# A hybrid decoder layer: zero products ahead of the first matmul, loads in quarters, one division for two heads, 410-column pieces, PSUM banks from 0

## The chip, the cores and the metric

One Trainium2 chip, eight NeuronCores (cores 0 to 3 are one die, 4 to 7 the other), one program on all eight. Each core takes 2,048 of the 16,384 tokens and nothing is exchanged between cores. The metric is the device time of one execution in microseconds, that of the slowest core. The time before is 931.87 us, the median of three runs (931.48 to 932.05).

## The reference

For x of 16384 x 1024 in float32:

```
q,k,v,g_att,h,B,C,g_conv,logits = split(x @ w_in)        # 1024 -> 10752 columns
group g (dilation d = 1, 4, 16), 8 heads of 64: token t attends t, t-d, ..., t-128d
att  = sum_g exp-weights(g) @ v(g), over the common sum z of all three groups
yB   = (att * silu(g_att)) @ w_att_out
yA   = (B * causal_conv3(C * h)) * silu(g_conv) @ w_conv_out
out  = (sigmoid(gA) * yA + sigmoid(gB) * yB) @ w_o
result = LayerNorm(2**0.25 * x + out) * ln_g + ln_b
```

The mixing weights of the three groups are their softmax denominators, so the sum over groups of U = P @ V is divided once by the sum z of all rows of P. The kernel keeps a column block of ones beside V, so that one product gives U in 64 partitions and z in the other 64.

## The kernel before

A small scheduler (`Sched`) takes operations in program order; each engine runs its own in that order, and waits are derived from what an operation reads and writes and from PSUM banks. TensorE's order is thus written out by hand in `build`. x lies transposed in SBUF as bf16: `xO` the core's own 2,048 tokens in four pieces of 512, `xH` the 2,048 before them (the halo). POOL issues the casting loads: weights (`load_next`, five slots of 512 KB, one unit each) and x (`load_x`). The order at the start is: V weight of group 1; piece 0 of `xO` in two halves (four of the eight k each); q/k weight of step 0; V weight of group 0; piece 1 in halves; pieces 2 and 3; V weight of group 2; halo piece 3; masks; a q/k weight; halo pieces 2, 1, 0.

Stages on TensorE:

1. *Start* (lines 745 to 768): per own piece w the V blocks of group 1, one K and one Q job of step 0, two V pairs of group 0; then the V jobs of group 2 and what needs the halo. A V pair is 16 matmuls of 256 columns, a K or Q job 8 of 512 (`proj`, L434). `Proj.matmuls(half)` multiplies one half of k as it lands.
2. *Twelve attention steps* (`step`), a head pair hp and a group ui each, in four quarters jj: `qk` (scores, L633), `softmax` (ACT exponential L639, DVE mask L648), fill jobs of the following step, then `pv` (L661) for the two heads, evicted on DVE: copied into `Uacc` for the first group (L680), added for the others (L682). After the third group `invert` (ACT: Ln in place L690, Exp of minus it into `rz` L692, per head) and `divide` (DVE: `rz` times the gate L698, then U times that L702, per head) are deferred into the next quarter, between the fill jobs. In this stage the fill jobs and `pv` rotate over banks 4 to 7, the scores use 0 to 3. Step 0's first fill job is the K job on halo piece 0. Steps 2 and 8 have only 9 fill jobs (2, 2, 3, 2), steps 3 and 9 have 12 (3 each), all K and Q jobs.
3. *Convolution* (`hc_jobs`, `sb_jobs`): for each of eight channel groups two matmul groups of 2 columns (the two tokens before the core's own, `xP`), four h and four C jobs of 512 columns, product in `chS`; then silu gate and B jobs. The first two groups are fill jobs of step 11.
4. *Merge* and *output* stages: gates, `w_conv_out`, `w_att_out`, then projection and LayerNorm per 128 tokens.

## Time and profile before

| | |
|---|---|
| profiled execution | 932.53 us |
| its span, core 0 (slowest) | 931.0 us |
| other cores | 929.3 to 930.3 us |
| TensorE matmul busy | 895.5 us, 96% |
| VectorE (DVE) busy | 464.9 us, 50% |
| ScalarE (ACT) busy | 371.3 us, 40% |
| GpSimd (POOL) busy | 74.1 us, 8% |
| granted TensorE clock, core 0 | 0.997 of full |
| share of the chain that ended last | PE 92%, ACT 2%, issue 2%, DMA 1%, DVE 1% |

The span runs from a core's first to its last instruction; the time of an execution is a little longer than the longest span. Busy shares are averages over stages with different limits; the chain says whose work each moment of the span waited for.

### The profile page before, as it was taken

How to read it: one execution, taken by the hardware profiler on the slowest of the kernel's cores; microseconds unless marked ns; L12 is line 12 of the kernel's file. 1: busy time of each engine (PE TensorE's matmuls, PEld its weight loads, DVE VectorE, ACT ScalarE, POOL GpSimd, SP SyncE). 2: the span in 40 equal slices, each digit the busy share in tenths (PEclk: the TensorE clock that was granted, in tenths of full speed). 3: DMA queues.
4: the chain of work that ended last, by engine and by line, in shares of the span. 5: the costliest groups of instructions: out<-in, count | busy, mean ns of one | idle time of the engine just before them, and what ended most of it. 6: DMA issues, size and time to landing. Idle time of an engine off the chain costs nothing.

```text
span 931.0 us, 15584 instructions; the slowest of 8 cores (929.3 to 931.0 us)
## 1 busy us (share of the span) xinstructions
PE 895.5 (96%) x5814; PEld 501.5 (54%) x5904; DVE 464.9 (50%) x670; ACT 371.3 (40%) x546; POOL 74.1 (8%) x86
## 2 busy tenths in 40 slices
PE   4999999999999999999999999999999999999995
PEld 2786765558585876455544444444444444444442
DVE  3233446645465544754575455544833333333686
ACT  0103348752556235856652222222322222222575
POOL 5000000000000000000000000000000000000266
PEclk9999999999999999999999999999999999999998
DMA  9996112111200212111222122112195222200384
GB/s 127 159 162 97 24 24 35 24 24 24 47 13 1 47 24 35 24 23 24 47 43 48 26 43 46 26 38 40 24 200 156 37 38 40 40 1 1 104 282 181
DMA packets 21674, 55.83 MB, mean 60 GB/s; under 512 B 1760, under 2 KB 9952, under 8 KB 21216
## 3 DMA queue, kind: packets, MB, share of 16 engines
q0 software_dynamic: 16560, 36.97, 25.1%
q1 hardware_dynamic: 4752, 17.33, 5.4%
q8 instruction: 49, 0.80, 0.4%
q10 hardware_dynamic: 288, 0.52, 0.1%
q14 instruction: 25, 0.20, 0.1%
HBM read 83.39 MB, written 8.39 MB: 99 GB/s over the span
## 4 chain that ended last, share of the span: by engine, by line
PE 92%; ACT 2%; issue 2%; DMA 1%; DVE 1%; POOL 0%; DVEq 0%; ACTq 0%; POOLq 0%
PE pp L434 85%; PE pp L661 4%; PE pp L633 3%; DMA xO<-xo 1%; ACT PT L639 1%; ACT Uacc L690 1%; DVE ys L854 0%; ACT rz L692 0%; DVE PT L648 0%; DVE ob L892 0%; ACT junk L871 0%; ACT KT L499 0%; DVE Uacc L680 0%; DVE sd L861 0%; DVE ob L912 0%
## 5 line engine op out<-in xcount | busy, mean ns | idle before, releaser
L434 PE MATMUL pp<-xO,wr 128*128 128x512 bf16 x2363 | 530.3, 379 | 5.5 <-issue 2.2
L434 PEld LDWEIGHTS pp<-xO,wr 128*128 128x128 bf16 x2432 | 234.9, 98 | 280.2 <-issue 3.2
L639 ACT ACTIVATE PT<-pp 128x1024 bf16<-128x1024 f32 x96 | 93.1, 1021 | 96.1 <-PE pp L633 96.0
L434 PE MATMUL pp<-wr,xO 128*128 128x256 bf16 x768 | 89.1, 277 | 13.9 <-DMA xO<-xo 12.8
L479 DVE CAST V<-pp 128x512 bf16<-128x512 f32 (+1 forms) x74 | 48.4, 655 | 90.2 <-PE pp L434 90.1
L434 PEld LDWEIGHTS pp<-wr,xO 128*128 128x128 bf16 x768 | 81.3, 120 | 20.8 <-issue 15.0
L345 POOL DMA_DIRECT2D wr<-ws x54 | 28.8, 534 | 754.5 <-PE pp L434 596.3
L682 DVE TENSOR_TENSOR Uacc<-Uacc,pp 128x512 f32<-128x512 f32 x64 | 53.4, 871 | 66.4 <-PE pp L661 62.8
L827 DVE TENSOR_TENSOR mS<-pp,gcS 128x512 f32<-128x512 f32 x32 | 22.1, 692 | 116.8 <-PE pp L434 116.8
L648 DVE TENSOR_TENSOR PT<-PT,mk_bf 128x1024 bf16<-128x1024 bf16 x96 | 65.3, 691 | 24.5 <-ACT PT L639 22.1
L499 ACT ACTIVATE KT<-pp 128x512 bf16<-128x512 f32 x72 | 40.9, 582 | 76.9 <-PE pp L434 76.8
L820 ACT ACTIVATE gcS<-pp,cst_sb 128x512 f32<-128x512 f32 x32 | 22.0, 687 | 112.6 <-PE pp L434 112.6
L434 PE MATMUL pp<-uT,wr 128*128 128x512 bf16 x251 | 60.0, 379 | 0.3
L586 DVE SCALAR_TENSOR_TENSOR acc<-chS,cst_sb,acc 128x512 f32<-128x512 f32 x64 | 48.1, 751 | 21.7 <-ACT acc L583 17.9
L661 PE MATMUL pp<-PT,V 128*128 128x128 bf16 x768 | 52.0, 219 | 4.0 <-ACT KT L499 3.3
L434 PE MATMUL pp<-wo,mT 128*128 128x512 bf16 x251 | 55.1, 379 | 0.4 <-DVE mS L827 0.2
L661 PEld LDWEIGHTS pp<-PT,V 128*128 128x128 bf16 x768 | 46.9, 98 | 14.7 <-issue 6.3
L569 DVE TENSOR_TENSOR chS<-pp,hS 128x512 f32<-128x512 f32 x32 | 22.1, 691 | 63.5 <-PE pp L434 63.5
L680 DVE COPY Uacc<-pp 128x512 f32<-128x512 f32 x32 | 32.2, 1085 | 37.7 <-PE pp L661 37.7
L581 ACT ACTIVATE sg<-pp 128x512 f32<-128x512 f32 x32 | 19.1, 597 | 71.0 <-PE pp L434 68.5
L564 ACT ACTIVATE hS<-pp 128x512 f32<-128x512 f32 x32 | 19.1, 598 | 62.4 <-PE pp L434 58.6
L906 POOL TENSOR_TENSOR ob<-ob,gb_sb 128x1024 f32<-128x1024 f32 x15 | 35.3, 2360 | 96.3 <-ACT ob L904 96.3
(58 smaller groups left out, 660.7 us busy)
## 6 DMA issues: line engine op xcount, KB each, us to landing
wr<-ws POOLq DMA_DIRECT2D x42, 512.0 KB, 6.0
xt<-xtok SPq DMA_DIRECT2D x16, 512.0 KB, 6.9
out<-ob SPq DMA_DIRECT2D x15, 512.0 KB, 3.0
xH<-xh POOLq DMA_DIRECT2D x4, 1024.0 KB, 57.4
wr<-ws POOLq DMA_DIRECT2D x8, 384.0 KB, 5.9
xO<-xo POOLq DMA_DIRECT2D x4, 512.0 KB, 17.1
xO<-xo POOLq DMA_DIRECT2D x2, 1024.0 KB, 33.5
wo<-wo POOLq DMA_DIRECT2D x2, 1024.0 KB, 20.7
```

Source lines behind the costliest of these rows:

```text
L345: S.add("pool", lambda e: [e.dma_start(out=wr[i][:, 0:n], in_=ws_d[UIDX[u]][:, 0:n])], writes=[("wr", i)], dma=f"wr{i}")
L434: inst = e.matmul(ps[bank][:, c0:c0 + n], lhs[k], rhs[k], start=(k == 0), stop=(k == len(lhs) - 1))
L479: S.add("dve", lambda e: e.tensor_copy(out=o_ap, in_=i_ap), reads=[("Vone", g)], writes=[("V", g, blk) for blk in blocks], banks=[b])
L499: S.add("act", lambda e: e.activation(out=o_ap, in_=i_ap, func=AF.Copy), writes=[("KT", s % 2, ti)], banks=[b])
L586: S.add("dve", lambda e, o=o, wt=wt: e.scalar_tensor_tensor(out=acc[i][:, :], in0=ch[:, d0 - o:d0 - o + 512], scalar=wt, in1=acc[i][:, :], ...
L633: inst = e.matmul(pp[h][:, i0 * 128:(i0 + cnt) * 128], KT[buf][hs, ko:ko + 128], QT[buf][hs, q * 128:(q + cnt) * 128], start=True, stop=True)
L639: S.add("act", lambda e: e.activation(out=PT[h][:, :], in_=pp[h][:, :], func=AF.Exp), writes=[("PT", h)], banks=[2 * h, 2 * h + 1])
L648: S.add("dve", lambda e: e.tensor_tensor(out=p_ap, in0=p_ap, in1=m_ap, op=ALU.mult), reads=["mk", ("PT", h)], writes=[("PT", h)])
L661: inst = e.matmul(ps[ub][:, c0:c0 + 128], V[g][:, vo:vo + 128], PT[h][:, i * 128:(i + 1) * 128], start=(i % 2 == 0), stop=(i % 2 == 1))
L680: S.add("dve", lambda e: e.tensor_copy(out=o_ap, in_=i_ap), writes=allu, banks=[ub])
L682: S.add("dve", lambda e: e.tensor_tensor(out=o_ap, in0=o_ap, in1=i_ap, op=ALU.add), reads=allu, writes=allu if d > 1 else [("Uacc", h, m)] ...
L906: S.add("pool", lambda e: e.tensor_tensor(out=ob[io][:, :], in0=ob[io][:, :], in1=gb[:, DM:2 * DM], op=ALU.add), reads=halves("ob", io, 0, ...
```

## The change

- Before anything else DVE clears 512 columns of `QT`, and TensorE multiplies them 26 times into bank 7; nothing reads the result.
- Own x is loaded in 16 quarters of a piece (two k each). The V weight of group 0 is loaded after all of own x, and its jobs run after the four pieces; per piece, V, K and Q jobs multiply quarter by quarter.
- In steps of the third group z and U of both heads are summed into one 128-partition tensor each (`rz`, `Uf`): `zadd` at once, `uadd` in the next quarter around the masks. Then one Ln, one Exp, one product with the gate and one with U.
- Channel groups 2 to 7 of the convolution compute their 2,050 columns in five pieces of 410, for which `xP` and `xO` lie side by side in one tensor `xC`; the two-column groups are gone there. Groups 0 and 1 stay.
- After step 11 the bank rotation starts at 0 instead of 4; the copies of gain and shift into PSUM wait for the same engine's last use of the banks too.

```diff
+        xC = at("xC", o_x, [128, 8, TOK + 32], BF16)
+        xOk, xP = xC[:, :, 32:TOK + 32], xC[:, :, 30:32]
...
+        XPARTS = 4
...
+        for w in range(4):
+            for q in range(XPARTS):
+                if w == 0 and q % 2 == 0:
+                    load_next()
+                load_x(True, w, q)
         load_next()
-        load_x(True, 0, 0)
-        load_x(True, 0, 1)
-        load_next()
-        load_next()
-        load_x(True, 1, 0)
-        load_x(True, 1, 1)
-        load_x(True, 2)
-        load_x(True, 3)
         load_next()
         load_x(False, 3)
...
+        S.add("dve", lambda e: e.memset(QT[0][:, 0:512], 0.0), writes=[("QT", 0, 0)])
...
+            def piece(i):
+                c0, n = 410 * i, 410
+                w = [("xO", w) for w in range(4) if c0 - 2 < 512 * w + 512 and c0 + n - 2 > 512 * w]
+                return xC[:, :, 30 + c0:30 + c0 + n], c0, n, w + ([] if i else ["xP"])
...
+            if fifths:
+                return [job(6.4, f, i) for i in range(5) for f in (h_fifth, c_fifth)]
...
+            def zadd(m, h, ub):
+                us, zs, sl = ROWS[h], ROWS[1 - h], slice(512 * m, 512 * (m + 1))
+                S.add("dve", lambda e: e.tensor_tensor(out=rz[us, :], in0=Uacc[zs, h, sl], in1=ps[ub][zs, :], op=ALU.add),
+                      reads=[("Uacc", h, m)], writes=[("rz", h)], banks=[ub])
+            def uadd(m, h, ub):
+                us, sl = ROWS[h], slice(512 * m, 512 * (m + 1))
+                S.add("dve", lambda e: e.tensor_tensor(out=Uf[us, :], in0=Uacc[us, h, sl], in1=ps[ub][us, :], op=ALU.add),
+                      reads=[("Uacc", h, m)], writes=[("Uf", h)], banks=[ub])
+            def invert():
+                S.add("act", lambda e: e.activation(out=rz[:, :], in_=rz[:, :], func=AF.Ln), reads=rzs, writes=rzs)
+                S.add("act", lambda e: e.activation(out=rz[:, :], in_=rz[:, :], func=AF.Exp, scale=-1.0), reads=rzs, writes=rzs)
...
+                S.add("dve", lambda e: e.tensor_tensor(out=aT[hp][:, sl], in0=Uf[:, :], in1=rz[:, :], op=ALU.mult),
...
                 qk(jj)
+                now, deferred[:] = list(deferred), []
+                for adds, _, _ in now:
+                    adds[0]()
                 for h in range(2):
                     softmax(jj, h)
+                for adds, _, _ in now:
+                    adds[1]()
+                mid = (len(chunks[jj]) + 1) // 2
+                for i, fn in enumerate(chunks[jj]):
+                    if i == mid:
+                        for _, _, div in now:
+                            div()
                     fn()
+                    if i == 0:
+                        for _, inv, _ in now:
+                            inv()
+                ubs = [pv(jj, 0)]
...
+        S.add("pe", lambda e: [e.matmul(ps[7][:, :], QT[0][:, 0:128], QT[0][:, 0:512], start=True, stop=True) for _ in range(26)][-1],
+              reads=[("QT", 0, 0)], banks=[7])
...
+            vs = [v_job(0, 1, (blk,)) for p in pairs for blk in p]
+            stages = [(vs, (0, 1)), (kq, (0, 1)), (vs + kq, (2, 3))] if w == 0 else [(vs + kq, range(XPARTS))]
...
+        run(v_jobs(0, 0, p1[1:9]))
...
-        rot[0], rot[1] = [4, 5, 6, 7, 0, 1, 2, 3], 0
+        rot[0], rot[1] = [0, 1, 2, 3, 4, 5, 6, 7], 0
```

## Rows read from the trace of the kernel before

**Rows 1.** The page: busy us (share of the span); costliest groups, busy and mean ns.
```profile
PE 895.5 (96%) x5814; PEld 501.5 (54%) x5904; DVE 464.9 (50%) x670; ACT 371.3 (40%) x546; POOL 74.1 (8%) x86
L434 PEld LDWEIGHTS pp<-xO,wr 128*128 128x128 bf16 x2432 | 234.9, 98 | 280.2 <-issue 3.2
```

**Rows 2.** Timeline of core 0, start: start us, us, engine, line, count, idle before.
```profile
1.67 2.19 DVE L420 MEMSET V<- 128x2560 bf16 x1 [1.67 <-PEq L208]
...
12.40 3.58 PE L434 MATMUL pp<-wr,xO 128*128 128x256 bf16 x16 [12.40 <-DMA xO<-xo]
...
16.37 2.74 PE L434 MATMUL pp<-wr,xO 128*128 128x256 bf16 x16 [0.40 <-DMA xO<-xo]
...
79.71 6.85 PE L434 MATMUL pp<-xH,wr 128*128 128x512 bf16 x31 [0.16 <-DVE V L479]
```

**Rows 3.** Timeline of core 1, engine PE, start stage.
```profile
43.63 7.15 PE L434 MATMUL pp<-wr,xO 128*128 128x256 bf16 x64
50.61 3.62 PE L434 MATMUL pp<-xO,wr 128*128 128x512 bf16 x16
```

**Rows 4.** Timeline of core 0, engine POOL: issues of x piece 3, halo piece 0.
```profile
7.15 0.87 POOL L398 DMA_DIRECT2D xO<-xo  x1
...
12.26 0.87 POOL L398 DMA_DIRECT2D xH<-xh  x1
```

**Rows 5.** DMA issues of core 0 at 7.15 and 12.26: count, size, us to landing.
```profile
xO<-xo POOLq DMA_DIRECT2D x1, 1024.0 KB, 35.8
...
xH<-xh POOLq DMA_DIRECT2D x1, 1024.0 KB, 65.0
```

**Rows 6.** Tile xH on core 7, first 100 us.
```profile
DMA to landing us min/median/max: 44.7/56.8/66.1
```

**Rows 7.** Timeline of core 0: scores from step 2's last quarter; a delayed PV.
```profile
164.65 0.62 PE L633 MATMUL pp<-QT,KT 64*128 64x128 bf16 x12
...
169.96 0.62 PE L633 MATMUL pp<-QT,KT 64*128 64x128 bf16 x12
...
177.95 0.61 PE L661 MATMUL pp<-PT,V 128*128 128x128 bf16 x8 [1.65 <-ACT KT L499]
...
178.49 0.62 PE L633 MATMUL pp<-QT,KT 64*128 64x128 bf16 x12
...
185.22 0.61 PE L633 MATMUL pp<-QT,KT 64*128 64x128 bf16 x12
```

**Rows 8.** Timeline of core 0, engine PE, convolution stage.
```profile
489.64 0.54 PE L434 MATMUL pp<-xP,wr 128*128 128x2 bf16 x16
490.05 27.79 PE L434 MATMUL pp<-xO,wr 128*128 128x512 bf16 x125
517.67 0.54 PE L434 MATMUL pp<-xP,wr 128*128 128x2 bf16 x16
```

**Rows 9.** Chain of waits of core 0: start us, us, what.
```profile
2.99 13.24 DMA xO<-xo
```

**Rows 10.** The page's DMA issues: size, median us to landing.
```profile
wr<-ws POOLq DMA_DIRECT2D x42, 512.0 KB, 6.0
...
wr<-ws POOLq DMA_DIRECT2D x4, 256.0 KB, 4.0
```

**Rows 11.** Windows of core 0: busy PE, PEld, DVE, ACT, POOL, PEclk, DMA, GB/s.
```profile
920.50:921.00 0.50, 0.26 (x2) 0.00 (x0) 0.50 (x3) 0.28 (x1) 0.50 (x2) 1.00 0.00 0
...
926.00:926.50 0.50, 0.00 (x0) 0.00 (x0) 0.00 (x0) 0.00 (x0) 0.00 (x0) 0.56 0.53 205
```

**Rows 12.** Groups by line and shape, core 0: count, busy us, mean ns.
```profile
L702 DVE TENSOR_TENSOR aT<-Uacc,rz 64x512 bf16<-64x512 f32 x32 | 22.0, 686 | 2.4 <-DVE rz L698 0.3
L690 ACT ACTIVATE Uacc<-Uacc 64x512 f32<-64x512 f32 x32 | 20.1, 629 | 3.5 <-DVE Uacc L682 2.8
L680 DVE COPY Uacc<-pp 128x512 f32<-128x512 f32 x32 | 32.2, 1085 | 37.7 <-PE pp L661 37.7
```

**Rows 13.** Line 682, core 0: duration ns min/median/max.
```profile
L682 DVE TENSOR_TENSOR Uacc<-Uacc,pp x64: 677/856/1103, 126.8 to 476.4; 128x512 f32<-128x512 f32 x64
```

More of the change, by code:

```diff
@@ L53, in _slot, with add @@
         return key
-    def add(self, eng, fn, reads=(), writes=(), banks=(), dma=None, ndma=1):
+    def add(self, eng, fn, reads=(), writes=(), banks=(), dma=None, ndma=1, own=False):
         is_dma = dma is not None
@@ L80, in add @@
             t = self.bank_last.get(b)
-            if t is not None and t[2] != eng:
+            if t is not None and (own or t[2] != eng):
                 need(t, "bank")
@@ L263, in build @@
         mk = at("mk_bf", take(2048), [128, MKW], BF16)
+        Uf = at("Uf", take(2048), [128, 512], F32)
         assert top[0] <= 229344, top
@@ L332, in uses_of @@
             if u[0] == "v":
[L333 removed]
+                return len(vpairs(u[2])) + (8 if u[1:] == (0, 1) else 0)
             if u[0] == "qk":
@@ L387, in vpairs, with load_x @@
             return [(b, b + 1) for b in range(0, NBLK[g], 2)]
[L390 to L393 removed]
+        def load_x(own, i, q=None):
             t, src, nm = (xO, xo_d, "xO") if own else (xH, xh_d, "xH")
[L395 to L397 removed]
+            nk = 8 if q is None else 8 // XPARTS
+            k0, name, sem = (0, (nm, i), f"{nm}{i}") if q is None else (nk * q, (nm, i, q), f"{nm}{i}_{q}")
             S.add("pool", lambda e: [e.dma_start(out=t[:, i, k0:k0 + nk, :],
                                                  in_=src[i][:, 512 * k0:512 * (k0 + nk)].rearrange("p (k c) -> p k c", c=512))],
[L400 removed]
+                  writes=[name], dma=sem)
         S.add("sp", lambda e: [e.dma_start(out=cst[:], in_=cst_d[:, :])], writes=["cst"], dma="cst")
[L403 to L411 removed]
+        for w in range(4):
+            for q in range(XPARTS):
+                if w == 0 and q % 2 == 0:
+                    load_next()
+                load_x(True, w, q)
+        load_next()
         load_next()
@@ L443, in __init__, with matmuls @@
                 self.cost, self.unit, self.parts, self.evict, self.bank = cost, unit, parts, evict, None
-            def matmuls(self, half=None):
+            def matmuls(self, part=None):
                 if self.bank is None:
                     self.bank = next_bank()
-                ks = ALLK if half is None else XH[half]
+                n = 8 // XPARTS
+                ks = range(8) if part is None else range(n * part, n * (part + 1))
                 _, wres = weight(self.unit, 256)
                 for lhs, rhs, n, c0, pieces in self.parts():
-                    if half is not None:
-                        pieces = [(XPART[half], w) for _, w in pieces]
+                    if part is not None:
+                        pieces = [(nm, w, part) for nm, w in pieces]
                     proj(self.bank, lhs, rhs, n, c0=c0, reads=[wres] + pieces, ks=ks)
@@ L749, in build @@
             kq = [k_job(0, 1 + w), q_job(0, w)]
-            rest = [v_job(0, 0, p1[1 + 2 * w + i]) for i in range(2)]
-            if w < 2:
-                first = [v_job(0, 1, (blk,)) for p in pairs for blk in p]
-                first, rest = (first, kq + rest) if w == 0 else (first + kq, rest)
-                for half in range(2):
-                    for j in first:
-                        j.matmuls(half)
-                        if half:
+            vs = [v_job(0, 1, (blk,)) for p in pairs for blk in p]
+            stages = [(vs, (0, 1)), (kq, (0, 1)), (vs + kq, (2, 3))] if w == 0 else [(vs + kq, range(XPARTS))]
+            for jobs, qs in stages:
+                for q in qs:
+                    for j in jobs:
+                        j.matmuls(q)
+                        if q == XPARTS - 1:
                             j.finish()
-            else:
-                rest = [v_job(0, 1, p) for p in pairs] + kq + rest
-            for j in rest:
-                j()
+        run(v_jobs(0, 0, p1[1:9]))
         rot[0], rot[1] = [4, 5, 6, 7], 0
         run(v_jobs(0, 2, vpairs(2)[8:16]))
-        S.add("dve", lambda e: e.tensor_copy(out=xP[:, :, :], in_=xH[:, 3, :, 510:512]), reads=[("xH", 3)], writes=["xP"])
+        S.add("dve", lambda e: e.tensor_copy(out=xP, in_=xH[:, 3, :, 510:512]), reads=[("xH", 3)], writes=["xP"])
         k_job(0, 0)()
@@ L782, in build @@
             step(s, fill[s])
-        for fns in deferred:
-            for fn in fns:
+        for adds, inv, div in deferred:
+            for fn in adds + [inv, div]:
                 fn()
-        rot[0], rot[1] = [4, 5, 6, 7, 0, 1, 2, 3], 0
+        rot[0], rot[1] = [0, 1, 2, 3, 4, 5, 6, 7], 0
         free.append(5)
@@ L839, in build @@
         S.add("dve", lambda e: e.tensor_copy(out=pp[3][:, :], in_=gb[:, 0:DM]),
-              reads=["gb"], writes=["gbp"], banks=[6, 7])
-        S.add("act", lambda e: e.activation(out=pp[2][:, :], in_=gb[:, DM:2 * DM], func=AF.Copy), reads=["gb"], writes=["gbq"], banks=[4, 5])
+              reads=["gb"], writes=["gbp"], banks=[6, 7], own=True)
+        S.add("act", lambda e: e.activation(out=pp[2][:, :], in_=gb[:, DM:2 * DM], func=AF.Copy), reads=["gb"], writes=["gbq"], banks=[4, 5], own=True)
         out_toks = {}
```

88 lines of the change are left out of this document (37 added, 51 removed).

## The prediction

> **What bounds the kernel now.** I read the page first: TensorE computes for 895.5 of 931.0 us [rows 1]. So time can only come out of its start, out of waits in the middle, or out of matmul time itself. The timed figure is 932.53 us for this execution, 1.53 above its span; the median of the three timed runs is 931.87, so what I sum up on the profiled execution may count 0.66 us that the median run never had.
>
> *The start.* In the timeline of core 0 TensorE's first matmul is at 12.40 [rows 2]. Its first 16 matmuls of 256 columns take 3.58 us, 0.22 each, against (50.61-43.63)/64 = 0.109 later on core 1 [rows 2, 3]: the array starts at its 1.2 GHz level. The 16 at 16.37 take 2.74, so it rises to 2.4 GHz about half-way, some 5.8 us after the first matmul. The other end of this stage matters more. Every core casts 10.75 MB of weights and inputs in through POOL's queue, and the last piece of the halo, issued at 12.26, lands 65.0 us later, at 77.3 on core 0 [rows 4, 5]; on core 7 the slowest of the four took 66.1, so 78.4 [rows 6]. Its first user, the first fill job of step 0, starts on core 0 at 79.71-0.16 = 79.55 [rows 2]. So core 0, the slowest, has 2.2 us to win there and core 7 next to nothing. After that job nothing waits for the early stream.
>
> *The middle.* The start-to-start distances of the score passes [rows 7] give the price of a quarter step. 185.22-178.49 = 6.73 is three jobs of 8 matmuls at 27.62/128 = 0.2158 [rows 8] (5.18) plus 1.55 for scores and PV. 169.96-164.65 = 5.31 has two jobs, whose price is 6.73-1.73 = 5.00: 0.31 lost. 178.49-169.96 = 8.53 has three: 1.80 lost, and the PV there waits 1.65 us behind an ACT eviction of KT [rows 7]. The same pattern of distances comes back once, in steps 8 and 9. Nowhere else does the deferred division cost TensorE anything.
>
> *The convolution stage* runs matmuls back to back; each halo group of 16 two-column matmuls takes 490.05-489.64 = 0.41 us [rows 8].
>
> **The change part by part.**
>
> *Loads in quarters, new order.* The first 2 MB (weight of V, x piece 0, weight of q/k) had the V weight of group 0 behind them; that weight now goes behind all of x. The q/k weight moves from fourth place to where the second half of x piece 0 was: 2.99+13.24 = 16.2 us [rows 9]. From there TensorE has the own-token jobs except the first two quarters of four V blocks: 128 x 0.109 + 64 x 0.2158 - 16 x 0.109 = 26.0 us, to 42.2. The V weight of group 0 lands as the last of 5.5 MB, where x piece 3 landed: 7.15+35.8 = 42.95 [rows 4, 5]. Then follow 256+40 matmuls of 256 columns and 8 of 512 (34.0) and the scores (1.55 less 16 PV matmuls of 128 columns, half of 0.109 each: 0.68): TensorE reaches the job that needs the last halo piece at 43.0+34.0+0.68 = 77.7, hardly later than the piece. So two limits meet, at 77.7 and at 77.3 to 78.4, and the slowest core starts step 0's jobs at 78.4 rather than 79.55.
>
> What could move the stream itself: there are 16 x transfers in place of 6. POOL's issue of a whole piece takes 0.87 us [rows 4]; even at that price 16 take 13.9, all issued before 26 us, far ahead of their turn in the queue. Per transfer: from 16.2 to 42.95 the stream moved 4 MB, among them four halves and weights, at 3.34 us per 512 KB; from 42.95 to 77.3 5.25 MB at 3.27, mostly in wholes. That is 0.5 us for some three extra transfers, at most 0.2 each, so 0 to 2 us for ten. I take 0.5: most of that difference may be chance. Start: **79.55 to 78.9, -0.6 us**, between -2.1 (all cores at 77.4) and +0.9 (80.4).
>
> A rule of the Trainium skill speaks against this edit. The rows: on a quiet queue 512 KB land in 6.0 us and 256 KB in 4.0 [rows 10]; the line through both leaves 2.0 us that don't depend on size, while in the full stream 512 KB follow each other every 3.3. "DMA: Bandwidth & Descriptors", section "Anatomy of one DMA — SWDGE (gpsimd) path", says a transfer issued by GpSimd costs about 2.0 us fixed plus its bytes, and the section "Bandwidth" advises batches of 1 MiB and more. By the rule read as a cost per transfer the sum would be 20 us worse; by the row it is a latency that a full queue hides.
>
> *Products of zeros.* DVE clears 512 columns of QT first (the V memset of 2,560 columns took 2.19 [rows 2], so about 0.5), and TensorE then multiplies 26 times 512 columns from about 2.3 us: 13 or 14 at 0.43, the rest at 0.216, done near 10.8; at the low level throughout 13.4. The first half of x let TensorE start at 12.40 [rows 2]; half of that half is there 1.7 us earlier, about 10.7. The products sit in front of the real work but end before the q/k weight in any case. They should make the array fast from its first real matmul, worth 16 x 0.11 and about 8 x 0.11 = 2.6 us of matmul time; here those are absorbed by the wait until 16.2, so their own part in the sum is **0**. The risk: the second V quarter ends near 13.2, and TensorE idles 3.1 us until 16.3. At the end of the kernel it stopped near 920.8 and the granted clock fell at 926.0 [rows 11], 5.2 us later. If it falls here, 26.0 us become up to 28.6 and step 0's jobs start as late as 79.6; on the other side nothing is to be had below 77.3.
>
> *Division of both heads together.* For each of 16 quarter tiles ACT does Ln and Exp on four half tensors of 0.629 [rows 12]; now two over 128 partitions. No row shows a 128 x 512 Ln; the time goes by columns (64-partition DVE products take 0.686, the 128-partition sums 0.677 at best [rows 12, 13]), so 1.26 in place of 2.52, and ACT's queue behind it (KT evictions, the next exponentials) moves up. DVE gets more: two sums to rz, two to Uf, a gate product and one product where it had two sums, a gate product and two products: one more instruction, 0.69 us per quarter. With two masks it has 8 x 0.69 = 5.5 us in a quarter of 5.0 or 6.73. Behind the U sums on DVE wait mask 1, the V copies and the next z sums, and behind these the PV passes. Walking through step 2: the z sums end up to 2.6 us into the next quarter, the masks 4.6 us into it, the PV pass needs them at 5.7 in a three-job quarter. It just fits, since the two-job quarters alternate with longer ones: 5.5+5.5+5.5+6.3 (step 3's quarter copies U twice at 1.09 instead of the z sums [rows 12]) against 5.0+6.73+5.0+6.73 = 23.5. The U sums also keep their PSUM bank until the next quarter; with four banks the third job after a PV pass needs it, 4.0 us in, and the sum is through by 3.3. Of 2 x (0.31+1.80) = 4.2 I take **-4.0 us**; the bounds are -4.2 and 0 (DVE becomes the limit). In the other steps with a division, and after step 11, there is no wait to win.
>
> *Pieces of 410.* For six of eight channel groups 64 matmuls of 512 and 16 of two columns (13.81+0.41) become 80 of 410. No row shows 410; between 0.109 at 256 and 0.2158 at 512 lies 0.1732, so 13.86: 0.36 less, **-2.1 us** for six. The weight load of 0.098 hides under it [rows 1]. ACT's and DVE's copies shrink with the columns. Bounds: -2.5 if the pieces cost nothing extra, +18 if a piece at an odd start costs what 512 columns cost; I take the line.
>
> *PSUM banks from 0.* Step 11's last banks are out of the way either way; before the output stage the first projection no longer uses a bank that was just read, where TensorE shows no pause worth a row: **0**. The same-engine waits for the gain and shift copies name instructions long finished.
>
> Sum: -0.6-0-4.0-2.1-0 = -6.7; 932.53-6.7 = **925.8 us**. Since the start's limit is where the halo lands and not where core 0 was, the same end holds against the median, as a gain of 6.1.
>
> **The rivals.**
> 1. *DVE takes over in the light steps.* For: 8 instructions against 5.0 us of TensorE, and 0.1 between dependent ones would make 6.3 each and 7.1 for the last, 26.0 against 23.5, so 2.5 us are lost where 2.1 were won. Against: the light quarters alternate. Then the middle gives 0: 932.53-0.6-2.1 = 929.8.
> 2. *The array falls back before 16.2, or the stream is late.* For: the 3 us without work. Against: 5.2 us at the end before it fell. Step 0's jobs at 79.6 to 80.4: 0 to +0.9 in place of -0.6, 926.4 to 927.3.
> 3. *Other side: a fixed cost per transfer in the stream.* Ten more at 2.0 [rows 10] put the last halo piece 20 us later, 98.4, and TensorE waits for it in step 0: 932.53+18.9-6.1 = 945.3. It is slower than before from 0.7 us per added transfer. Against it, the 0.2 at most that the stream shows.
> 4. *The start gains fully*, all cores at 77.4, no loss in the middle: 932.53-2.1-4.2-2.3 = 923.9.
>
> **How the numbers follow.** Forecast 0.60 (own range 924.5 to 926.8), rival 1 0.13, rival 2 0.13, rival 3 0.03, rival 4 0.09; 0.02 for 410-column pieces at the price of 512 (about 946). A change under 0.2% (1.9 us) can't be told from none. Faster holds all but rival 3 and the last case, with some room for both beside it: 0.92 faster, 0.03 same, 0.05 slower. Range 923.4 to 929.0, which takes in rivals 2 and 4 and what lies half-way to rival 1.
>
> **What would show it.** Right: first matmuls near 2.3 us, real work at about 10.5 and without a break from 16.3, score passes starting at 77 to 78, first halo job near 78.4 to 79 waiting for a DMA; distances 5.0 and 6.73 through steps 2, 3, 8 and 9; 80 matmuls of 410 in 13.9 us and no xP group after step 11. Wrong: the last halo piece well after 79; 256-column matmuls at 0.21 after 16.2; PV waiting for a DVE mask in step 2 or 8; 410 columns above 0.18.

## The result and the profile after

The changed kernel takes 928.97 us (median of 7 runs, 928.32 to 930.27) against 931.87 before: 0.9971 of it, 95% interval 0.9960 to 0.9982. That is 2.9 us faster where 6.1 to 6.7 were forecast. The profiled execution of it is the fastest of its runs, 928.32 us, with a span of 926.8 on core 0; that of before is 0.66 us above its median. So the two profiles stand 4.2 us apart, the medians 2.9.

The page of the changed kernel, its span, and the first row of its busy times (the same views as [rows 1]):

```profile
span 926.8 us, 15705 instructions; the slowest of 8 cores (924.8 to 926.8 us)
PE 906.0 (98%) x5930; PEld 510.9 (55%) x5930; DVE 477.2 (51%) x691; ACT 349.0 (38%) x514; POOL 80.5 (9%) x96
```

TensorE looks busier, but 7.1 us of that are the products of zeros. The table cuts core 0 of both kernels at three places: the first job that needs the last halo piece (the "halo job"), the first matmul behind step 11, and the end of the merge stage. The times are starts of rows of the timeline, the last of the chain of waits (79.71, 475.83 and 914.0 us before; 81.11, 473.2 and 909.0 after).

| stretch, core 0 | before | after | difference | forecast |
|---|---|---|---|---|
| start, to the first halo job | 79.71 | 81.11 | +1.4 | -0.6 |
| steps 0 to 11 | 396.1 | 392.1 | -4.0 | -4.0 |
| convolution and merge | 438.2 | 435.8 | -2.4 | -2.1 |
| output stage | 17.0 | 17.8 | +0.8 | 0 |
| span | 931.0 | 926.8 | -4.2 | -6.7 |

Two terms of the sum came in, the start got longer where it should have got shorter, and so did the end, which was not in the sum. The start of the halo job over all cores (core 0 to 7): before 79.71, 78.27, 78.19, 77.91, 78.80, 77.74, 78.04, 78.46 (mean 78.4); after 81.11, 79.15, 81.17, 80.38, 80.58, 80.91, 79.18, 80.33 (mean 80.35). So the loss is 2.0 on the mean core, and 1.4 between the slowest.

The timeline of TensorE in the start of core 0, after (start us, us, engine, line, operation, count, idle before), the same view as [rows 2]:

```profile
1.88 7.14 PE L779 MATMUL pp<-QT 128*128 128x512 bf16 x26 [1.88 <-DVE QT L415]
11.60 3.53 PE L432 MATMUL pp<-wr,xC 128*128 128x256 bf16 x16 [2.58 <-DMA xC<-xo]
16.80 1.89 PE L432 MATMUL pp<-xC,wr 128*128 128x512 bf16 x8 [1.67 <-DMA wr<-ws]
...
22.69 1.04 PE L432 MATMUL pp<-wr,xC 128*128 128x256 bf16 x8 [0.53 <-DMA xC<-xo]
...
28.22 1.04 PE L432 MATMUL pp<-wr,xC 128*128 128x256 bf16 x8 [0.15 <-DMA xC<-xo]
...
32.13 1.04 PE L432 MATMUL pp<-wr,xC 128*128 128x256 bf16 x8 [2.01 <-DMA xC<-xo]
...
46.43 28.11 PE L432 MATMUL pp<-wr,xC 128*128 128x256 bf16 x256 [0.24 <-DMA wr<-ws]
74.37 1.89 PE L432 MATMUL pp<-xH,wr 128*128 128x512 bf16 x8
76.10 4.53 PE L432 MATMUL pp<-wr,xH 128*128 128x256 bf16 x40
80.56 0.62 PE L652 MATMUL pp<-QT,KT 64*128 64x128 bf16 x12
81.11 1.25 PE L432 MATMUL pp<-xH,wr 128*128 128x512 bf16 x5
```

Three things are to be seen. The work on the q/k weight starts at 16.80, near the forecast (16.2 to 16.3). The own-token work behind it waits three times for a piece of x (0.53, 0.15 and 2.01 us). And the work on the V weight of group 0, 34.7 us of it, starts at 46.43, not at 43.0; from there TensorE has no pause until the halo job, which doesn't wait for the halo. The weight itself, issued from 13.93 on (issues of core 0 around 13.9: count, size, us to landing; the view of [rows 5]):

```profile
wr<-ws POOLq DMA_DIRECT2D x1, 512.0 KB, 32.2
```

It landed at 46.1, 3.15 us after the slot that I had read off before. Over the eight cores it landed at 44.2 to 46.2, mean 45.4 (issue time plus time to landing on each core). On every one of them its work starts 0.24 us later, at 44.47 to 46.43, mean 45.6, and 45.6+34.7 = 80.3 is the mean halo job. So this landing is what the start ends on, on all eight cores. TensorE was through with the work before it at 43.8 to 46.2, mean 45.1: it waits 0.7 to 1.3 us on cores 1, 2 and 4 and 0.8 on core 5, and on the other four the two come within 0.3 us of each other. Cores 1, 2 and 4:

```profile
44.47 28.11 PE L432 MATMUL pp<-wr,xC 128*128 128x256 bf16 x256 [0.68 <-DMA wr<-ws]
46.26 28.11 PE L432 MATMUL pp<-wr,xC 128*128 128x256 bf16 x256 [1.20 <-DMA wr<-ws]
45.67 28.11 PE L432 MATMUL pp<-wr,xC 128*128 128x256 bf16 x256 [1.26 <-DMA wr<-ws]
```

### The profile page after: what moved, and what is told of

It reads as the page before. It is cut to its first block, busy times and chain, and to the rows that moved or that the text cites. A ratio compares the mean times of both kernels' runs of the same rounds, so it can differ in the third digit from the quotient of the medians.

```text
span 926.8 us, 15705 instructions; the slowest of 8 cores (924.8 to 926.8 us)
## 1 busy us (share of the span) xinstructions
PE 906.0 (98%) x5930; PEld 510.9 (55%) x5930; DVE 477.2 (51%) x691; ACT 349.0 (38%) x514; POOL 80.5 (9%) x96
## 4 chain that ended last, share of the span: by engine, by line
PE 94%; DMA 3%; issue 1%; ACT 1%; POOL 1%; DVE 1%; DVEq 0%; ACTq 0%; POOLq 0%
PE pp L432 86%; PE pp L680 5%; PE pp L652 3%; DMA xC<-xo 3%; POOL xC L398 1%; ACT PT L658 0%; DVE ys L887 0%; DVE PT L667 0%; ACT junk L913 0%; ACT junk L904 0%; POOL wr L349 0%; DVE ob L945 0%; DVEq L104 0%; ACT ob L937 0%; DVE sd L894 0%
## 5 line engine op out<-in xcount | busy, mean ns | idle before, releaser
L432 PE MATMUL pp<-xC,wr 128*128 128x512 bf16 (+2 forms) x2560 | 540.7, 368 | 1.7 <-DMA wr<-ws 1.7
L432 PEld LDWEIGHTS pp<-xC,wr 128*128 128x128 bf16 x2560 | 245.5, 98 | 272.4 <-issue 5.2
L432 PE MATMUL pp<-wr,xC 128*128 128x256 bf16 x768 | 89.5, 276 | 5.5 <-DMA xC<-xo 5.3
L432 PEld LDWEIGHTS pp<-wr,xC 128*128 128x128 bf16 x768 | 80.9, 119 | 15.0 <-issue 8.3
L701 DVE TENSOR_TENSOR Uacc<-Uacc,pp 128x512 f32<-128x512 f32 x32 | 32.1, 1051 | 47.8 <-PE pp L680 47.8
L598 ACT ACTIVATE sg<-pp 128x512 f32<-128x512 f32 x32 | 19.1, 597 | 69.5 <-PE pp L432 67.1
L566 DVE TENSOR_TENSOR chS<-pp,hS 128x410 f32<-128x410 f32 x30 | 17.5, 584 | 51.1 <-PE pp L432 51.1
L432 PEld LDWEIGHTS pp<-wo,mT 128*128 128x128 bf16 x256 | 25.0, 98 | 30.2
```

The costliest lines, as they stand in the source:

```text
L432: inst = e.matmul(ps[bank][:, c0:c0 + n], lhs[k], rhs[k], start=(k == 0), stop=(k == len(lhs) - 1))
L701: S.add("dve", lambda e: e.tensor_tensor(out=o_ap, in0=o_ap, in1=i_ap, op=ALU.add), reads=allu, writes=allu if d > 1 else [("Uacc", h, m)] ...
```

## What the experiments showed

Each ratio is to the kernel before on the same chip; e1 to e4 ran on one chip, e5 to e10 on another. The other columns are of the profiled execution: the number of x transfers, the landing of the last halo piece (mean of the eight cores), the start of the halo job of step 0, and the length of the DRAIN with which POOL closes the program (the same to 0.03 us on all cores; more of it under "The longer end").

| kernel | ratio to before, 95% | x transfers | last halo piece | halo job, mean / slowest core | POOL's DRAIN |
|---|---|---|---|---|---|
| before | 1 | 6 | 77.5 | 78.4 / 79.7 | 8.24 |
| changed | 0.9971 (0.9960 to 0.9982) | 16 | 78.5 | 80.3 / 81.2 | 9.06 |
| e1_old_start | 0.9934 (0.9921 to 0.9948) | 6 | 76.4 | 78.1 / 79.5 | 8.25 |
| e2_before_56 | 0.9999 (0.9989 to 1.0008) | 6 | 76.4 | 78.0 / 78.6 | 8.25 |
| e3_six_loads | 0.9979 (0.9969 to 0.9988) | 6 | 76.4 | 82.0 / 84.4 | 8.25 |
| e4_no_zeros | 0.9965 (0.9952 to 0.9979) | 16 | 78.9 | 80.3 / 81.5 | 9.06 |
| e5_count_only | 0.9965 (0.9953 to 0.9978) | 16 | 78.4 | 79.8 / 80.8 | 9.06 |
| e6_old_start_zeros | 0.9941 (0.9927 to 0.9954) | 6 | 76.6 | 78.3 / 78.9 | 8.24 |
| e7_no_fifths | 0.9956 (0.9944 to 0.9969) | 6 | 76.9 | 78.2 / 79.0 | 8.24 |
| e8_more_zeros | 0.9980 (0.9971 to 0.9990) | 16 | 78.1 | 79.9 / 83.4 | 9.04 |
| e9_ten_tiny | 0.9966 (0.9953 to 0.9979) | 6 + 10 of 1 KB | 78.5 | 79.3 / 81.9 | 8.56 |
| e10_start_alone | 1.0039 (1.0026 to 1.0052) | 16 | 78.3 | 80.1 / 82.5 | 9.06 |

In the five kernels with the new order, two things can end the start, the landing of the V weight of group 0 and TensorE's own-token work ahead of it (means of the eight cores; where TensorE was through is the start of the V weight's work less the idle time just before it):

| kernel | x transfers | V weight lands | TensorE through | V weight's work starts |
|---|---|---|---|---|
| changed | 16 | 45.4 | 45.1 | 45.6 |
| e4_no_zeros | 16 | 45.2 | 45.2 | 45.5 |
| e8_more_zeros | 16 | 44.7 | 45.0 | 45.2 |
| e10_start_alone | 16 | 44.9 | 45.1 | 45.4 |
| e3_six_loads | 6 | 42.5 | 47.2 | 47.2 |

**e1_old_start**, the whole new start undone, everything else kept:

```diff
-        XPARTS = 4
+        XPARTS = 2
...
-        for w in range(4):
-            for q in range(XPARTS):
-                if w == 0 and q % 2 == 0:
-                    load_next()
-                load_x(True, w, q)
         load_next()
+        load_x(True, 0, 0)
+        load_x(True, 0, 1)
+        load_next()
+        load_next()
+        load_x(True, 1, 0)
+        load_x(True, 1, 1)
+        load_x(True, 2, 0, 2)
+        load_x(True, 3, 0, 2)
         load_next()
...
-        S.add("dve", lambda e: e.memset(QT[0][:, 0:512], 0.0), writes=[("QT", 0, 0)])
...
-            stages = [(vs, (0, 1)), (kq, (0, 1)), (vs + kq, (2, 3))] if w == 0 else [(vs + kq, range(XPARTS))]
...
-        run(v_jobs(0, 0, p1[1:9]))
+            rest = [v_job(0, 0, p1[1 + 2 * w + i]) for i in range(2)]
...
+                for half in range(2):
```

> The changed kernel with the whole start as before (load order, halves and wholes, no zero products, the old order of TensorE's jobs); the new division, the 410-column pieces, the banks and the 56 semaphores stay. Theory A (the new start is what ate the gain): the middle's 4.2 us and the convolution's 2.4 us stay whole and cost 0.6 at the end, so 931.9-4.2-2.4+0.6 = 925.9 us, step 0's first fill job on halo piece 0 between 77.7 and 79.6 us. Rival B (something later gives the gain back, and the start is no worse than the old one): 928 to 929 us.

TensorE's jobs in the start are in the order of before. Measured 0.9934, 3.4 us less than the changed kernel. Its timeline of TensorE on core 0:

```profile
12.22 3.51 PE L434 MATMUL pp<-wr,xC 128*128 128x256 bf16 x16 [12.22 <-DMA xC<-xo]
16.12 1.91 PE L434 MATMUL pp<-wr,xC 128*128 128x256 bf16 x16 [0.40 <-DMA xC<-xo]
18.89 3.61 PE L434 MATMUL pp<-xC,wr 128*128 128x512 bf16 x16 [0.85 <-DMA wr<-ws]
22.34 5.40 PE L434 MATMUL pp<-wr,xC 128*128 128x256 bf16 x48
...
77.86 4.49 PE L434 MATMUL pp<-xH,wr 128*128 128x512 bf16 x20
```

From the q/k weight at 18.89 on there is no pause at all: 77.86-18.89 = 59.0 us of work without a gap, on core 1 too (18.74 to 77.71). The job doesn't wait for the halo, which landed at 76.9. So in the old order the start is set by where the q/k work begins, and on seven of eight cores that is 0.14 us after the weight's landing (18.2 to 19.6). Core 2, the slowest, is the exception: the weight landed at 19.27, but the 16 matmuls before it took 3.58 us where core 0 has 1.91, at the low level of the clock, and the q/k work began at 20.28. The V jobs of group 0, 14 us, are what fills the time in which x pieces land.

**e2_before_56**, the kernel before with 56 semaphores allocated:

```diff
-        dsems = [es.enter_context(nc.semaphore(f"dsem{i}")) for i in range(40)]
+        dsems = [es.enter_context(nc.semaphore(f"dsem{i}")) for i in range(56)]
```

> The kernel before with 56 semaphores allocated for transfers instead of 40, nothing else. In the changed kernel 6.36 us pass on core 0 from the last waiting instruction's start to the span's end, before 5.77. Theory A (each allocated semaphore costs some 0.04 us at the end of the program): 6.4 here too, 932.5 us. Rival B (the 0.6 comes from transfers or the end of the output stage): 5.8, 931.9 us.

Nothing: 0.9999. It also shows what chance does to the start of one and the same program: its slowest core has the halo job at 78.6 where the profile of before has 79.7, while the means are 78.0 and 78.4.

**e3_six_loads**, the changed kernel with x in six transfers at the places of the sixteen:

```diff
-        for w in range(4):
-            for q in range(XPARTS):
-                if w == 0 and q % 2 == 0:
-                    load_next()
-                load_x(True, w, q)
+        load_next()
+        load_x(True, 0, 0, 2)
+        load_next()
+        load_x(True, 0, 2, 2)
+        load_x(True, 1, 0, 2)
+        load_x(True, 1, 2, 2)
+        load_x(True, 2, 0, 4)
+        load_x(True, 3, 0, 4)
```

> The changed kernel, but own x is loaded in six transfers as before (halves, halves, whole, whole) in the new order; TensorE still works quarter by quarter, two or four of them now arriving together. Theory A (each extra transfer delays the landings behind it by 0.2 to 0.4 us): the V weight of group 0 lands near 42.5 to 43 instead of 44 to 46, step 0's first fill job starts at 77.7 to 78.5, 926.2 us. Rival B (the new order or the work beside it slows the stream, not the count of transfers): the weight still lands at 45 to 46, 928.5 to 929 us.

The landing came as theory A had it: the V weight of group 0 at 41.8 to 43.8, mean 42.5, which is 2.9 us earlier than with sixteen. The time did not. TensorE was not ready for it:

```profile
16.21 3.57 PE L435 MATMUL pp<-xC,wr 128*128 128x512 bf16 x8 [0.93 <-DMA wr<-ws]
...
34.22 1.87 PE L435 MATMUL pp<-wr,xC 128*128 128x256 bf16 x8 [3.64 <-DMA xC<-xo]
35.89 1.83 PE L435 MATMUL pp<-xC,wr 128*128 128x512 bf16 x4
37.55 1.04 PE L435 MATMUL pp<-wr,xC 128*128 128x256 bf16 x8
...
49.71 28.11 PE L435 MATMUL pp<-wr,xC 128*128 128x256 bf16 x256
```

This is core 3. With 1 MB pieces it waits 3.64 us at 30.6, and the array comes back at its low level (256 columns at 0.21, 512 at 0.43, until 37.5). The two together put the start of the V weight's work to 49.71 although the weight was there at 43.8; the mean over cores is 47.2, and 47.2+34.7 = 81.9 is again the mean halo job. So both theories were half right: fewer transfers land earlier, and the new order can't use it, because work that used to fill the waits now stands behind all of x. On the mean halo job the new order alone costs 3.8 us with six transfers (82.0 against 78.1 in e1), and with sixteen 0.6 (80.3 against 79.8 in e5): there the finer pieces take some of the waits away again.

**e4_no_zeros**, the changed kernel without the products and the memset:

```diff
-        S.add("dve", lambda e: e.memset(QT[0][:, 0:512], 0.0), writes=[("QT", 0, 0)])
...
-        S.add("pe", lambda e: [e.matmul(ps[7][:, :], QT[0][:, 0:128], QT[0][:, 0:512], start=True, stop=True) for _ in range(26)][-1],
-              reads=[("QT", 0, 0)], banks=[7])
```

> The changed kernel without the zero products and the memset for them. Theory A (the start is bound by the stream's landings, matmul time ahead of 16 us is absorbed): within 0.5 us of the changed kernel, 928.5 to 929.5. Rival B (the products keep the array at its upper level and so save time): 1 to 2.6 us slower, 930 to 931.6. Rival C (they disturb the stream): faster, 927 to 928.

0.9965 beside 0.9971, mean halo job 80.3 beside 80.35: the zeros are worth nothing here, as forecast.

**e5_count_only**, loads and jobs in the order of before, but x in sixteen transfers:

```diff
-        for w in range(4):
-            for q in range(XPARTS):
-                if w == 0 and q % 2 == 0:
-                    load_next()
+        load_next()
+        for q in range(4):
+            load_x(True, 0, q)
+        load_next()
+        load_next()
+        for w in range(1, 4):
+            for q in range(4):
                 load_x(True, w, q)
-        load_next()
         load_next()
...
+                for half in range(4):
```

> The changed kernel with the loads in the order of before and TensorE's jobs in the order of before, but x still in sixteen quarter transfers, and no products of zeros. So against e1_old_start only the number of x transfers differs, against the changed kernel only the order and the zeros. Theory A (the order is what costs: it takes the V jobs of group 0, 14 us of work, out of the waits between x pieces, so TensorE reaches the halo job late): first halo-0 job at 77.7 to 79.0, as in e1_old_start, and 926.3 to 927.0 us, although the V weight of group 0 and the pieces behind it may land some 1 to 3 us late. Theory B (ten more transfers are what costs): first halo-0 job at 80 or later, 928.3 to 929.3 us. Rival C (both cost, about half each): 79.0 to 79.8, 927.4 to 927.9. First output issue: if the longer issue (1.2 to 1.4 us in place of 0.4) goes with sixteen x transfers, it is there again and adds 0.5.

0.9965, so against e1 the count costs 0.0031, 2.9 us (1.2 to 4.6 by the two intervals). Theory A is wrong on the time. The median, 928.05, lies between the ranges of C and B, and so does the mean halo job, 79.8; by its slowest core, 80.8, it is B. One thing beside the count differs from e1: for pieces 0 and 1 TensorE goes through the jobs quarter by quarter and not half by half. Core 2, TensorE:

```profile
13.24 4.68 PE L433 MATMUL pp<-wr,xC 128*128 128x256 bf16 x24 [0.33 <-DMA xC<-xo]
20.11 5.30 PE L433 MATMUL pp<-xC,wr 128*128 128x512 bf16 x16 [2.19 <-DMA wr<-ws]
```

Of the 2.9, part is late landing: the q/k weight's work starts at 19.4 on the mean where e1 has 19.1. Part is the clock: after an idle stretch of 1.9 to 2.3 us, four of eight cores do these 16 matmuls in 5.1 to 5.3 us in place of 3.61 (the other four, after 1.8 to 2.2 us, do not), and in e1 (idle for 0 to 1.6 us) none does. And 0.8 is the longer end, below.

**e6_old_start_zeros**, e1 with the zeros; against e1:

```diff
+        S.add("dve", lambda e: e.memset(QT[0][:, 0:512], 0.0), writes=[("QT", 0, 0)])
...
+        S.add("pe", lambda e: [e.matmul(ps[7][:, :], QT[0][:, 0:128], QT[0][:, 0:512], start=True, stop=True) for _ in range(26)][-1],
+              reads=[("QT", 0, 0)], banks=[7])
```

> e1_old_start with the 26 products of zeros (and the memset of their operand) put back. Theory A (they make the array fast by 9 us, but in the old order TensorE then still waits for the q/k weight, which landed at 18.7 to 18.9 in e1_old_start, so they win nothing): 926.1 to 926.5 us, q/k matmuls of 512 columns begin at 18.4 to 18.9 and are at 0.22 each only if the clock did not fall in the idle time before them, at 0.43 for some of them if it did (then up to +1.7, 928.0). Rival B (they shorten the start): the halo-0 job 1 us or more earlier than in e1_old_start on the mean of cores, 925.3 or less.

0.9941: no different from e1.

**e7_no_fifths**, e1 without the pieces of 410:

```diff
-            fifths = cc >= 2
+            fifths = False
```

> e1_old_start without the pieces of 410 columns (the six channel groups go back to four pieces of 512 and the two-column halo job): what is left of the change is the joint division, x inside xC, the banks and the waits. Theory A (division alone is 4.2, pieces 2.1 to 2.4, they add up): 926.3+2.1 to 2.4 = 928.4 to 928.7 us, score distances in steps 2, 3, 8 and 9 at 5.0 and 6.7, 64 matmuls of 512 and 16 of two columns in 13.8+0.4 again. Rival B (the 410-column pieces win nothing themselves; the 2.4 us of the convolution and merge stage come from the banks or from less work on DVE and ACT): 926.3 to 926.8.

0.9956. What is left (division, x in xC, banks) is worth 4.1 us, and the pieces of 410 are worth 0.0022, 2.0 us, with an interval of some 1.7 either way. The traces are sharper. From the end of step 11's last PV pass to the end of the last matmul core 0 takes 444.8 us before, 444.4 in e7 and 442.35 in e1 and in the changed kernel, and the other cores take the same to 0.02 us: 2.1 for the pieces, and 0.3 for what else changed there (x in xC, banks, waits). Theory A. The score passes that had lost time [rows 7] now stand like this, here on the changed kernel's core 0; the distances are the same in e1 and e7:

```profile
159.54 0.61 PE L652 MATMUL pp<-QT,KT 64*128 64x128 bf16 x12
...
166.26 0.62 PE L652 MATMUL pp<-QT,KT 64*128 64x128 bf16 x12
...
171.28 0.62 PE L652 MATMUL pp<-QT,KT 64*128 64x128 bf16 x12
...
178.00 0.62 PE L652 MATMUL pp<-QT,KT 64*128 64x128 bf16 x12
...
184.73 0.62 PE L652 MATMUL pp<-QT,KT 64*128 64x128 bf16 x12
```

5.02 and 6.72 in place of 5.31 and 8.53, and 5.01 and 6.73 in place of 5.32 and 8.53 in steps 8 and 9: 4.2 us.

**e8_more_zeros**, the changed kernel with zeros in the early gaps:

```diff
-        S.add("pe", lambda e: [e.matmul(ps[7][:, :], QT[0][:, 0:128], QT[0][:, 0:512], start=True, stop=True) for _ in range(26)][-1],
+        S.add("pe", lambda e: [e.matmul(ps[7][:, :], QT[0][:, 0:128], QT[0][:, 0:512], start=True, stop=True) for _ in range(34)][-1],
...
+                    if w == 0 and q < 2 and jobs is vs:
+                        S.add("pe", lambda e, n=(4, 8)[q]: [e.matmul(ps[7][:, :], QT[0][:, 0:128], QT[0][:, 0:512], start=True, stop=True) for _ in range(n)][-1],
+                              reads=[("QT", 0, 0)], banks=[7])
```

> The changed kernel with more products of zeros: 34 in place of 26 at the start, 4 behind the first quarter of the V blocks and 8 behind the second, so that TensorE has no idle time of more than about 1 us before the q/k weight. Theory A (part of the loss in the new start is the clock that falls again in the idle stretches before 16.8: 16 matmuls of 256 columns in 3.53 us or 8 of 512 in 3.2 to 3.4 us, 1.4 to 1.8 us too much on each core): these rows come at 1.9 and 1.9 us, the own-token work ends 1.2 to 1.8 earlier; on cores whose V weight of group 0 is later than that (it landed at 44.5 to 46.1) the wait for it takes its place, so the halo-0 job comes 0 to 1.0 earlier, 80.0 to 81.0 on the slowest core, 928.0 to 929.0 us. Rival B (the clock was most of the loss): halo-0 job at 78.5 to 79.5 on the slowest core, 926.9 to 927.6 us.

In the q/k matmuls the clock did what theory A says. Core 1 of this kernel, and core 1 of the changed kernel for the same jobs:

```profile
15.39 1.89 PE L432 MATMUL pp<-xC,wr 128*128 128x512 bf16 x8
```

```profile
15.47 3.38 PE L432 MATMUL pp<-xC,wr 128*128 128x512 bf16 x8 [2.45 <-DMA wr<-ws]
```

The gain did not reach the halo job. On core 1 of the changed kernel TensorE waited 0.68 us for the V weight in spite of its slow matmuls (the row at 44.47 in the section on the result), so the 1.5 us that they cost were hidden there. Over the eight cores TensorE was through at 45.0 in place of 45.1, and the mean halo job moved by 0.5, from 80.3 to 79.9, of which the V weight's earlier landing (44.7 in place of 45.4) would give as much alone. Cores 1, 3 and 7 have their halo job at 77.5 to 77.9, the value that I had forecast, but that is the landing too: the V weight came at 42.6 to 42.9 there. In e10, which has only the 26 products, it came at 42.5 to 43.3 on cores 3, 5 and 7, and their halo jobs stand at 78.1 to 78.4. The slowest core sets the time, and it got no better: on core 4 x pieces were late, TensorE stood 2.31 us, and its next eight matmuls of 256 columns took 1.76 us in place of 1.04.

```profile
33.16 1.76 PE L432 MATMUL pp<-wr,xC 128*128 128x256 bf16 x8 [2.31 <-DMA xC<-xo]
34.72 1.91 PE L432 MATMUL pp<-xC,wr 128*128 128x512 bf16 x4
...
48.74 28.11 PE L432 MATMUL pp<-wr,xC 128*128 128x256 bf16 x256
```

**e9_ten_tiny**, e1 with ten transfers of 1 KB more:

```diff
...
+        def tiny(i):
+            S.add("pool", lambda e: [e.dma_start(out=tin[:, 2 * i:2 * i + 2], in_=cst_d[:, 0:2])], writes=[("tin", i)], dma=f"tin{i}")
...
         load_x(True, 0, 0)
+        tiny(0)
         load_x(True, 0, 1)
+        tiny(1)
...
         load_x(True, 3, 0, 2)
+        for i in (7, 8, 9):
+            tiny(i)
```

> e1_old_start with ten extra transfers of 1 KB (two constants per partition) in POOL's queue among the six x transfers, at the places where the sixteen quarters would have their extra ten; nothing waits for them and they carry no bytes to speak of. Theory A (a transfer costs the stream 0.1 to 0.2 us whatever its size; that is what delays the landings with sixteen x transfers): last halo piece 1 to 2 us later than in e1_old_start (76.9 on core 0), first halo-0 job 79 to 80 on the slowest core, 927.0 to 928.0 us. Rival B (it is not the number of transfers, but their size: pieces of 256 KB move more slowly): landings as in e1_old_start, 926.0 to 926.6 us. Beside it: if the long issue of the last output store (1.9 to 2.4 us for both in place of 1.0) goes with the number of transfers, it is there in this kernel too and adds 0.9 to 1.4 us; if it goes with the quarters themselves it stays at 1.0.

0.9966, 3.0 us slower than e1 (1.3 to 4.7 by the two intervals), with nothing to speak of in bytes. The last halo piece landed at 78.5 on core 0 (76.9 in e1), and on the mean of the eight cores at 78.5 (76.4): 0.2 us per transfer. The q/k weight's work starts at 19.9 on the mean (19.1). Core 0 has both losses:

```profile
16.15 1.91 PE L446 MATMUL pp<-wr,xC 128*128 128x256 bf16 x16 [0.53 <-DMA xC<-xo]
21.06 5.30 PE L446 MATMUL pp<-xC,wr 128*128 128x512 bf16 x16 [3.00 <-DMA wr<-ws]
...
81.94 0.38 PE L446 MATMUL pp<-xH,wr 128*128 128x512 bf16 x1 [0.16 <-DVE V L490]
```

This core 0 loses 2.2 at the landing and 1.7 at the clock, and it is the slowest core; the other seven do the 16 matmuls in 3.61. Theory A: the end of the stream comes as late as with sixteen quarters (78.1 to 78.9 in the table), so there it is the number of transfers and not their size.

**e10_start_alone**, the changed kernel without the joint division and without the pieces of 410:

```diff
-            fifths = cc >= 2
+            fifths = False
...
-            def zadd(m, h, ub):
...
-            def uadd(m, h, ub):
...
-            def invert():
...
+            def invert(m):
...
+                    deferred.append((lambda jj=jj: invert(jj), lambda jj=jj: divide(jj)))
```

> The changed kernel with the division of before (one head after the other) and without pieces of 410 columns: the new start (quarters, new order, products of zeros) alone, beside x inside xC and the banks. Theory A (the parts add up; the new start is a loss of 2.6 us against e1_old_start and of about 1 to 2 against before, whose slowest core had a start of 79.7 where e1's cores have 77.4 to 79.5, and 0.6 to 1 us of it is the longer last issue): 932.8 to 934.8 us. Rival B (the new start costs only because the other parts took away waits that hid it; alone it is harmless): 931.4 to 932.2 us.

1.0039, 3.6 us slower than before, a little more than theory A said (935.43 against 932.8 to 934.8). Its slowest core has its halo job 2.8 us later than that of before, and its end is the longer one, 0.8 more. Its score distances lose what those of before lose (5.31 and 8.53, 5.57 and 8.28). The parts add up: +3.6 (e10), -4.1 (e7) and -2.0 (e1 less e7) make -2.5, and the whole change measured -2.7 by its ratio; each ratio is uncertain by about 1.2, and the 0.3 us of banks and waits is in e10 and in e7.

**The longer end.** From the last matmul to the end of the span core 0 takes 10.2 us before and 11.0 in the changed kernel, and so do the other cores. What ends last there is the DRAIN with which POOL closes the program. Core 0 of before, of the changed kernel, of e9 and of e10, then core 3 of e3 (count, duration in ns three times, start us twice):

```profile
L104 POOLq DRAIN  x1: 8240/8240/8240, 922.5 to 922.5; - x1
L104 POOLq DRAIN  x1: 9057/9057/9057, 917.5 to 917.5; - x1
L104 POOLq DRAIN  x1: 8560/8560/8560, 918.1 to 918.1; - x1
L104 POOLq DRAIN  x1: 9060/9060/9060, 922.2 to 922.2; - x1
L104 POOLq DRAIN  x1: 8242/8242/8242, 920.8 to 920.8; - x1
```

In the changed kernel it ends at 926.6, 0.2 us before the span does. It takes 8.2 us in all six kernels with six x transfers, 9.0 to 9.1 in all five with sixteen, whatever their order and whatever stands in the middle (e10 has the old division and no pieces of 410), and 8.56 with six and ten of 1 KB. So the 0.8 us of the output stage goes with the quarters of x. Semaphores allocated are out (e2). How much of it is the number of transfers and how much their kind stays open, since ten tiny ones cost 0.3 and not 0.8.

A second thing differs at the end, and could be taken for the cause: ACT's issue of the last two stores. In the changed kernel, in e10 (core 0 of both) and in e3 (core 3):

```profile
920.51 1.94 ACTq L931 DMA_DIRECT2D out<-ob  x2
925.35 1.00 ACTq L917 DMA_DIRECT2D out<-ob  x2
923.57 2.29 ACTq L934 DMA_DIRECT2D out<-ob  x2
```

It is long in the changed kernel and short in e10, where the end is as late, and long on this core of e3, where the end is the short one. So it does not set the end. What makes it long stays open.

## Why the prediction was wrong, by its own steps

*The start, -0.6, is the step that failed: +1.4 between the slowest cores, +2.0 on the mean, outside its bounds of -2.1 and +0.9.* The term in it that was mis-sized is the price of ten more transfers in the stream, taken as 0.5 us in all and put on the last halo piece alone.

- "The V weight of group 0 lands as the last of 5.5 MB, where x piece 3 landed", at 42.95: it landed at 46.1 on core 0 and at 45.4 on the mean, and its work began right behind it on all eight cores. With six transfers the same weight lands at 42.5 (e3). So ten more transfers cost 2.9 us at that place, 0.3 each, and all ten stand ahead of the one landing that 34.7 us of TensorE's work hang on. At the last halo piece they cost 2.1 (e9 against e1, 0.2 each). I had taken 0.5 there, and nothing at the weight.
- The row behind it (3.34 against 3.27 us per 512 KB) did not bear the bound of 0.2 us each. It was read as "some three extra transfers"; the first stretch has 6 transfers for 4 MB and the second 7 for 5.25, which is 0.7 more per 4 MB. Half a microsecond over that would have been 0.8 each, so two stretches so much alike could not price a transfer at all.
- The own-token work, 26.0 us from 16.2 to 42.2 "without a break": it took until 43.8 to 46.2, mean 45.1. Each piece of x carries 32*0.109+16*0.2158 = 6.9 us of work, and a piece lands about every 6.6 us (36.0 and 42.6 in e1), so on any core where a piece is late TensorE waits (0.53, 0.15 and 2.01 us in the rows of core 0), and has nothing else to do. I had checked the ends of the stretch and not the pieces inside it. In the changed kernel this cost nothing by itself, since the weight came later still; it is the second limit, 2.9 us worse than forecast as well, and with six transfers it is the one that counts (e3, 47.2).
- The clock, a part of my rival 2, argued against there by the 5.2 us of idleness at the kernel's end before it fell. Here the q/k matmuls behind 1.5 to 2.5 us of idleness took 3.15 to 3.5 us in place of 1.67 to 1.89 on five of eight cores (core 1 above: 3.38), which is 1.3 to 1.6 us each; on core 0 it hit the V quarters at 11.60 instead, where the wait for the q/k weight absorbs it. So the argument against it was wrong: the reading of the end said when the granted clock fell in the record, not how the array works after a pause. But these losses belong to the second limit, and the wait for the V weight hid them. Where the weight came early they show: on core 3 of e10 it landed at 42.5, the q/k matmuls took 2.93, and its work began at 43.4.

Rival 2 said that the array falls back or the stream is late, and gave 926.4 to 927.3. Its second half has the mechanism, at too small a price: a halo job of 80.4 at most, where 80.3 is the mean and 81.2 the slowest core. Rival 3's mechanism, a cost per transfer, is the same one at 0.2 to 0.3 in place of 2.0 us. For the 2.0 I had a rule, "about 2.0 us fixed" per transfer issued by GpSimd (the Trainium skill, "DMA: Bandwidth & Descriptors", section "Anatomy of one DMA — SWDGE (gpsimd) path"), and said that read as a cost per transfer it gives 20 us for ten. The same section puts most of the 2 us down to completion latency, and the runs agree: 2.1 us were measured for e9's ten.

What the forecast held to be the limit, the halo's landing (77.3 to 78.4), moved too, to 78.6 on core 0 and 78.5 on the mean, and was still never reached: TensorE comes 2.5 us after it on core 0.

*Products of zeros, 0*: right (e4, e6). *Division, -4.0*: right, 4.0 by the stretch, 4.2 by the distances, 4.1 by e7; DVE did not become the limit, so rival 1 is out. *Pieces of 410, -2.1*: right, 2.1 by the traces of e7 and e1; so 480 matmuls took 6*14.22-2.1 = 83.2 us, 0.1734 each, on the line that I took (0.1732). *Banks and the rest, 0*: 0.3 won. *Nothing at the end*: wrong by 0.8. It was put at nothing without a look at what closes the program; POOL's last DRAIN is 0.8 longer with x in sixteen transfers.

Sum with the measured terms: +1.4-4.0-2.4+0.8 = -4.2, the difference of the spans. The rest to 2.9 is which executions were profiled: before's lies 0.66 above its median, the changed kernel's 0.65 below. Rival 4 is out. That two terms came out to 0.3 us does not make the start right; the forecast for the whole was twice the gain. The time lies just inside the stated range (923.4 to 929.0), and that is luck: its upper end was put half-way to rival 1, a loss that did not come.

**The version to keep** is e1_old_start, 0.9934 of before and some 3 us under the changed kernel (2.9 beside e4, run on the same chip, 3.4 by the two ratios): all of the change but its start. It has neither of the two losses: its mean halo job stands at 78.1 and its DRAIN at 8.25. With the zeros (e6) it is the same.

## What to carry to other kernels

When a load moves behind others, price what hangs on its landing: here 34.7 us of work hung on the last item of the first half of a full queue, so each small delay ahead of it came through in full. In the old order other work filled the waits; moving it behind all the loads took that cover away from every piece. When two limits stand within a microsecond of each other, taking one away wins next to nothing, and here it made the other worse: with six transfers (e3) the weight came 2.9 us earlier and TensorE was through 2.1 us later. A wait that looks long is not yet the one that ends last; check it against a kernel that has it and not the loss, as e10 and e3 do here for ACT's issue. And read a stretch "without a break" piece by piece, and per core: the slowest of eight sets the time, so what varies between cores (the V weight's landing by 2 us, clock losses of 0 or 1.7) costs at its worst and not at its mean.

## What the runs showed of the hardware

- Ten transfers of 1 KB in a full stream delayed its end by 2.1 us (78.5 against 76.4, means of eight cores, e9 and e1), 0.2 each, and the kernel by some 3.0. Sixteen x transfers in place of six put the weight behind them from 42.5 (e3) to 45.4 (changed kernel), 0.3 each.
- POOL's closing DRAIN takes 8.2 us in the kernels with six x transfers, 9.0 to 9.1 with sixteen, 8.56 with six and ten of 1 KB (e9), and the span ends 0.2 us behind it.
- TensorE after an idle stretch of about 2 us in the first 35 us ran up to 8 matmuls of 512 columns at its 1.2 GHz level (0.43 us each) on some cores and not on others: 1.92 us of idleness on core 0 of e5 cost nothing, 2.19 on core 2 cost 1.7.
- A matmul of 410 columns takes 0.173 us start to start, between 0.109 for 256 and 0.2158 for 512: the price goes by columns (e7 against e1).
- ACT's issue of the last two output stores takes 1.0 us in some kernels and 1.5 to 2.8 in others, whose last stage has the same instructions; nothing in these runs isolates it, and it did not move the end.
